# A transformer layer on one NeuronCore: eight of the second FFN weight's eleven chunks as seven block products in two passes

**Trace summary.** How to read it: one execution, slowest core, us unless ns; L and a number is a source line. 1 busy time by engine, 2 the same in 40 slices (tenths; PEclk the granted TensorE clock), 3 DMA queues, 4 the chain that set the end, 5 groups by cost and what they waited for, 6 DMA issues and landing times.

```text
span 839.5 us, 10301 instructions
## 1 busy us (share of the span) xinstructions
PE 829.2 (99%) x3943; PEld 693.0 (83%) x3943; DVE 509.3 (61%) x864; ACT 353.8 (42%) x560; POOL 27.0 (3%) x75
## 2 busy tenths in 40 slices
PE   9999999999999999999999999999999999999996
PEld 6888889788888888888888988888888888888885
DVE  5459899887789888685653976434333433222237
ACT  6564656775555536524422632222222222211122
POOL 1610000000000000000000001000000000000000
PEclk9999999999999999999999999999999999999998
DMA  7462122112222121222262214222222222222202
GB/s 227 154 237 89 54 97 101 51 51 101 69 82 78 73 101 55 97 101 85 69 249 99 100 53 162 92 97 100 100 100 100 100 100 101 100 101 101 97 4 101
DMA packets 16248, 84.51 MB, mean 101 GB/s; under 512 B 1856, under 2 KB 4164, under 8 KB 7632
## 3 DMA queue, kind: packets, MB, share of 16 engines
q1 hardware_dynamic: 13904, 76.89, 25.7%
q0 software_dynamic: 2016, 6.86, 2.5%
q10 hardware_dynamic: 288, 0.20, 0.1%
HBM read 81.82 MB, written 2.13 MB: 100 GB/s over the span
## 4 chain that ended last, share of the span: by engine, by line
PE 86%; DVE 10%; ACT 2%; issue 1%; DMA 0%; DVEq 0%; ACTq 0%
PE bank L1380 55%; PE bank L1634 19%; PE bank L1439 3%; PE bank L1697 2%; PE bank L1556 2%; DVE sel L980 2%; DVE w_all L903 2%; PE bank L1543 2%; DVE top L978 1%; DVE probsT L1082 1%; ACT w_all L553 1%; PE bank L1518 1%; PE bank L1520 1%; DVE probs L1085 1%; DVE probs L1069 1%
## 5 line engine op out<-in xcount | busy, mean ns | idle before, releaser
L1380 PE MATMUL bank<-x_hi,w_all 128*128 128x512 f32 x1392 | 335.4, 390 | 0.0
L1380 PEld LDWEIGHTS bank<-x_hi,w_all 128*128 128x128 f32 x1392 | 259.9, 188 | 53.7 <-ACT w_all L553 0.2
L903 DVE TENSOR_TENSOR w_all<-raw,w_all 128x2048 fp32r<-128x2048 f32 x65 | 149.0, 2292 | 128.4 <-ACT w_all L553 105.8
L1380 PE MATMUL bank<-x_lo,w_all 128*128 128x512 f32 x696 | 176.5, 391 | 0.0
L1380 PEld LDWEIGHTS bank<-x_lo,w_all 128*128 128x128 f32 x696 | 129.3, 188 | 26.1
L553 ACT ACTIVATE w_all<-raw 128x2048 fp32r<-128x2048 f32 x45 | 86.4, 1919 | 94.6 <-PE bank L1634 85.5
L1634 PE MATMUL bank<-w_all,h_hi 128*128 128x512 f32 x352 | 96.7, 389 | 0.0
L1634 PEld LDWEIGHTS bank<-w_all,h_hi 128*128 128x128 f32 x352 | 66.0, 188 | 13.8 <-DVE w_all L1315 0.2
L1634 PE MATMUL bank<-w_all,h_lo 128*128 128x512 f32 x176 | 56.8, 389 | 0.0
L842 ACT ACTIVATE h_hi<-swi 128x512 f32 (+1 forms) x22 | 13.9, 632 | 94.2 <-DVE swi L1292 94.2
L572 ACT ACTIVATE gates<-bank 128x512 f32<-128x512 f32 x30 | 17.9, 597 | 71.6 <-PE bank L1380 64.2
(11 more groups left out here) (285 smaller groups left out, 945.9 us busy)
## 6 DMA issues: line engine op xcount, KB each, us to landing
raw<-in_stream SPq DMA_DIRECT2D x67, 1024.0 KB, 4.8
resid<-in_x POOLq DMA_DIRECT2D x1, 2048.0 KB, 10.8
xraw<-in_xT SPq DMA_DIRECT2D x6, 256.0 KB, 5.0
out<-result SPq DMA_DIRECT2D x3, 512.0 KB, 2.6
bias_b<-bias_vectors POOLq DMA_DIRECT2D x1, 1024.0 KB, 9.4
bias_a<-bias_vectors POOLq DMA_DIRECT2D x1, 1024.0 KB, 12.3
ln_g<-in_g POOLq DMA_DIRECT2D x2, 512.0 KB, 8.0
ln_b<-in_b POOLq DMA_DIRECT2D x2, 512.0 KB, 9.2
```

Source lines behind the costliest of these rows:

```text
L903: dve.tensor_tensor(lo, raw[:, s, :], hi.bitcast(f32), ALU.subtract).then_inc(lo_ready, 1)
L1380: ins = pe.matmul(dst, lhs[a](k), rhs[b](k), start=n == 0, stop=n == n_all - 1)
```

**Starting point.**

| | before |
|---|---|
| median of 3 runs | 840.84 us (840.82 to 840.88) |
| the profiled execution: own time / span | 841.28 us / 839.5 us |
| TensorE (PE) busy | 829.2 us, 99% of the span, 3943 matmuls |
| VectorE (DVE) busy | 509.3 us, 61% |
| ScalarE (ACT) busy | 353.8 us, 42% |
| DMA, whole span | 84.51 MB, mean 101 GB/s |
| mean granted TensorE clock | 0.997 |
| share of the chain that ended last, by engine | PE 86%, DVE 10%, ACT 2% |

**Computes.**

```python
h = silu(x @ w_ffn_in[:, :D_FF]) * (x @ w_ffn_in[:, D_FF:])   # 512 x 2816
x = layer_norm(ALPHA * x + h @ w_ffn_out)                     # w_ffn_out: 2816 x 1024
```

**Patch.** The first eight chunks of the second weight become a 2 x 2 block product: rows split into the chunk's two tiles, columns into halves of 512, and the hidden layer into two row tiles and two halves of 256 tokens. Seven products of 2 x 3 matmuls (two token tiles, three parts) replace eight: 42 matmuls a chunk where there were 48. The first pass over the eight chunks does four products, the second pass loads the same chunks again and does three, with 1536 of the 2048 columns; then come the last three chunks as before. For these:

- VectorE forms sums of weight blocks (three of 512 columns a chunk in the first pass, two in the second) ahead of the high part.
- VectorE and ScalarE form sums of hidden blocks in the first eight pairs; those of the second pass are stored to a tensor in device memory and loaded again (`g_back`) on GpSimd's queue.
- A third weight buffer, `spare`, takes every third load from the fifth load on.
- ScalarE copies the seven finished products out of PSUM, and VectorE adds them to the residual in twelve additions of 128 x 1024.

```diff
 N_CHUNKS = FOUT0 + FT // 2
+BLOCKED = 8
+N_LOADS = N_CHUNKS + BLOCKED
+PLAIN0 = FOUT0 + 2 * BLOCKED
+FIRST_PASS = ((2, 1, (4, 5)), (1, 0, (6, 7)), (0, 3, (0, 1)), (3, 2, (2, 3)))
+SECOND_PASS = ((0, 0, (4, 5)), (2, 2, (6, 7)), (1, 1, (0, 1)))
+ADDS = ((0, 0, 0, 1, True), (1, 0, 0, 1, False), (1, 1, 1, 1, True), (2, 0, 0, 1, False), (2, 1, 0, 1, True),
+        (3, 0, 0, -1, False), (3, 0, 1, 1, True),
+        (4, 1, 0, 1, False), (4, 1, 1, -1, False), (5, 0, 1, 1, False), (5, 1, 1, 1, False), (6, 1, 1, 1, False))
 
...
+    h_hi4, h_lo4 = [h[:].rearrange("p t (b n) -> p (t b) n", b=2) for h in (h_hi, h_lo)]
+    mixed = at("mixed", R + 80 * K, [P, 5, 256], f32)
+    g_hi = at("g_hi", R + 85 * K, [P, 3, 256], f32r)
+    g_lo = at("g_lo", R + 116 * K, [P, 3, 256], f32r)
+    g_back = at("g_back", 0, [P, 5, 2, 3, 256], f32r)
+    spare = at("spare", R + 112 * K, [P, CHUNK_COLS], f32)
+    kept = [at(f"kept{i}", R + 4 * K * j + 44 * K * lo, [P, 2, 512], f32)
+            for i, (j, lo) in enumerate(((3, 0), (3, 1), (4, 0), (4, 1), (5, 0), (5, 1), (6, 0)))]
...
+            if q < 2:
+                return raw[:, 1 - q], raw_loaded[1 - q], 16 * ((FOUT0 + q) // 2)
+            i, turn = (1, 0, 2)[(q - 2) % 3], (q - 2) // 3
+            if i == 2:
+                return spare, spare_loaded, 16 * (turn + 1)
+            return raw[:, i], raw_loaded[i], 16 * ((FOUT0 + 1 - i) // 2 + turn + 1)
+        def width_of(q):
+            return 1536 if BLOCKED <= q < 2 * BLOCKED else CHUNK_COLS
+        def g_parts(j):
+            if j < 5:
+                return g_back[:, j, 0], g_back[:, j, 1]
+            return h_hi4[:, 4 * (j - 5):4 * (j - 5) + 3, :], h_lo4[:, 4 * (j - 5):4 * (j - 5) + 3, :]
 
...
+            with sp.Fori(4, FOUT0 + 1, 2) as c:
                 for j in range(2):
 
                     sp.wait_ge(lo_ready, c - 2 + j)
                     sp.dma_start(raw[:, j, :], stream[bass.ds(c + j, 1)].rearrange("a p n -> p (a n)")).then_inc(raw_loaded[j], 16)
+            for q in range(1, N_LOADS - FOUT0):
+                place, loaded, _ = raw_of(q)
+                if q == 4:
+                    sp.wait_ge(h_lo_ready, FT)
+                else:
+                    sp.wait_ge(lo_ready, FOUT0 + q - (2 if q < 4 else 3))
+                sp.dma_start(place[:], stream[FOUT0 + q - (BLOCKED if q >= BLOCKED else 0)]).then_inc(loaded, 16)
...
+                pool.wait_ge(g_lo_ready, p + 1)
+                for i, part in enumerate((g_hi, g_lo)):
+                    pool.dma_start(g_dram[2 * p + i], part[:]).then_inc(g_stored, 16)
...
+            pool.wait_ge(up_done, FT)
+            for j in range(BLOCKED):
+                if j >= 5:
+                    pool.wait_ge(ffn_chunk_done, j - 4)
+                for i, part in enumerate(g_parts(j)):
+                    pool.dma_start(part, g_dram[2 * j + i]).then_inc(g_loaded[j], 16)
 
 
...
+                if not plain:
+                    act.wait_ge(hidden_ready, 2 * p + 2)
+                    act.wait_ge(mixed_ready, p + 1)
+                    act.activation(h_hi4[:, bass.ds(4 * p, 3), :], mixed[:, 0:3, :], ACT.Copy)
+                    act.activation(h_hi4[:, bass.ds(4 * p + 3, 1), :], swi4[:, 3:4, :], ACT.Copy).then_inc(h_hi_ready, 2)
+                    if not first:
+                        act.wait_ge(g_stored, 32 * p)
+                    act.activation(g_hi[:, 0:2, :], mixed[:, 3:5, :], ACT.Copy)
+                    act.activation(g_hi[:, 2:3, :], swi4[:, 0:1, :], ACT.Copy).then_inc(g_hi_ready, 1)
+                    return
...
+            def take(first, homes):
+                for i, pair in enumerate(homes):
+                    if i < len(homes) - 1:
+                        act.wait_ge(part_done, first + i + 1 - (first > 0))
+                    else:
+                        act.wait_ge(ffn_chunk_done, BLOCKED * (1 + (first > 0)))
+                    for a in range(2):
+                        copy = act.activation(kept[first + i][:, a, :], banks[pair[a]][:], ACT.Copy)
+                    copy.then_inc(part_taken, 1)
+            for q in range(1, N_LOADS - FOUT0 - 1):
+                place, loaded, count = raw_of(q)
+                if q < 2 * BLOCKED:
+                    act.wait_ge(sums_ready, q + 1)
+                else:
+                    act.wait_ge(loaded, count)
+                wait_used(act, FOUT0 + q - 2)
+                s = slice(0, width_of(q))
+                act.activation(parts_of(FOUT0 + q)[0][:, s], place[:, s], ACT.Copy).then_inc(hi_ready, 1)
+                if q == BLOCKED:
+                    take(0, [pair for _, _, pair in FIRST_PASS])
+                if q == 2 * BLOCKED:
+                    take(len(FIRST_PASS), [pair for _, _, pair in SECOND_PASS])
+            place, loaded, count = raw_of(N_LOADS - 1 - FOUT0)
+            act.wait_ge(loaded, count)
+            wait_used(act, N_LOADS - 3)
...
 
-            def ffn_pair(p, parity, first=False, early=False):
+            def block_sums(q):
+                place, loaded, count = raw_of(q)
+                w11, w12, w21, w22 = [place[:, 512 * i:512 * (i + 1)] for i in range(4)]
+                dve.wait_ge(loaded, count)
+                if q < BLOCKED:
+                    step(dve.tensor_tensor(w12, w11, w22, ALU.add))
+                    step_wait()
+                    step(dve.tensor_tensor(w11, w21, w11, ALU.subtract))
+                    step_wait()
+                    dve.tensor_tensor(w21, w21, w22, ALU.add).then_inc(sums_ready, 1)
+                else:
+                    step(dve.tensor_tensor(w21, w12, w22, ALU.subtract))
+                    step_wait()
+                    dve.tensor_tensor(w12, w11, w12, ALU.add).then_inc(sums_ready, 1)
...
+                if plain and p == PAIRS - 1:
+                    block_sums(0)
                 low(2 * p + (FIN0 + 2), FIN0 % 2)
...
                     dve.scalar_tensor_tensor(swi[:, j, :], swi[:, j, :], 0.5, banks[4 * parity + 2 + j][:], ALU.mult,
                                              ALU.mult).then_inc(hidden_ready, 1)
+                if not plain:
+                    dve.wait_ge(hidden_ready, 2 * p + 2)
+                    e1, e2, o1, o2 = [swi4[:, i:i + 1, :] for i in range(4)]
+                    dve.tensor_tensor(mixed[:, 0:1, :], e1, o2, ALU.add)
+                    dve.tensor_tensor(mixed[:, 1:2, :], o1, o2, ALU.subtract)
+                    dve.tensor_tensor(mixed[:, 2:4, :], swi4[:, 0:2, :], swi4[:, 2:4, :], ALU.add)
+                    dve.tensor_tensor(mixed[:, 4:5, :], e2, e1, ALU.subtract).then_inc(mixed_ready, 1)
+                    dve.wait_ge(mixed_ready, p + 1)
+                    dve.wait_ge(g_hi_ready, p + 1)
+                    dve.tensor_tensor(g_lo[:, 0:2, :], mixed[:, 3:5, :], g_hi[:, 0:2, :].bitcast(f32), ALU.subtract)
+                    dve.tensor_tensor(g_lo[:, 2:3, :], e1, g_hi[:, 2:3, :].bitcast(f32), ALU.subtract).then_inc(g_lo_ready, 1)
+                    dve.wait_ge(h_hi_ready, 2 * p + 2)
+                    dve.tensor_tensor(h_lo4[:, bass.ds(4 * p, 3), :], mixed[:, 0:3, :],
+                                      h_hi4[:, bass.ds(4 * p, 3), :].bitcast(f32), ALU.subtract)
+                    dve.tensor_tensor(h_lo4[:, bass.ds(4 * p + 3, 1), :], o2,
+                                      h_hi4[:, bass.ds(4 * p + 3, 1), :].bitcast(f32), ALU.subtract).then_inc(h_lo_ready, 2)
+                    return
...
-            for c in range(FOUT0, N_CHUNKS - 2):
-                low(c + 1)
-            end = (N_CHUNKS - 1) % 2
+            def add_part(n):
+                part, i, j, sign, first = ADDS[n]
+                v = resid[:, 2 * i:2 * i + 2, 512 * j:512 * (j + 1)]
+                dve.wait_ge(part_taken, part + 1)
+                step_wait()
+                if first:
+                    step(dve.scalar_tensor_tensor(v, v, ALPHA, kept[part][:], ALU.mult, ALU.add))
+                else:
+                    step(dve.tensor_tensor(v, v, kept[part][:], ALU.add if sign > 0 else ALU.subtract))
+            block_sums(1)
+            dve.wait_ge(x1_scaled, TOK)
+            for q in range(1, N_LOADS - FOUT0 - 1):
+                if q + 1 < 2 * BLOCKED:
+                    block_sums(q + 1)
+                hi, lo = parts_of(FOUT0 + q)
+                s = slice(0, width_of(q))
+                dve.wait_ge(hi_ready, FOUT0 + q)
+                dve.tensor_tensor(lo[:, s], raw_of(q)[0][:, s], hi[:, s].bitcast(f32), ALU.subtract).then_inc(lo_ready, 1)
+                if BLOCKED < q < 2 * BLOCKED:
+                    add_part(q - BLOCKED - 1)
+            for n in range(BLOCKED - 1, len(ADDS)):
+                add_part(n)
...
-                        for tok in (2, 3, 0, 1):
-                            if j == 0 and kk == 0 and tok == 0:
+                        for tok in (1, 2, 3, 0) if k0 else (2, 3, 0, 1):
+                            if k0 and j == 0 and kk == 0 and tok != 1:
```

(98 more changed lines are left out.)

**Effect.** The edit cost 0.53% of the run time.

The changed kernel took 845.62 us (844.91 to 846.09, 4 runs) against 840.86 us (840.82 to 841.09) of the kernel before: a ratio of 1.0053, 95% interval 1.004 to 1.0065. It is 4.8 us slower, though it runs 48 matmuls fewer. The profiled execution took 845.9 us, its span 844.1 us.

A forecast was written before the change was run, and what follows sets the result against it. It took TensorE to bound this stretch, with waits for VectorE and loads after the change: 840.8 - 10.9 + 3.6 + 5 + 3.5 + 2 + 0.5 = 844.5 us, range 839.5 to 849, chance of slower 0.76.

The forecast's parts named there:

- 48 matmuls at 0.227 us are saved, 10.9 us: Second FFN product: leaving out 6 of 48 matmuls in each of eight chunks removes 10.9 us.
- Chunk 1 is late by 3.6 us: First pass: VectorE, free only at 714.7 us, readies chunk 1 at 721.4; chunk 0 ends at 717.8: 3.6 us lost.
- Chunk 2 is late by 4 us: First pass: chunk 3's load and sums precede chunk 2's low part; ready 730.9 against 726.9, 5 to 6 lost if reload slows it.
- The lower clock costs about 2 us: TensorE's granted clock may fall in the predicted gaps, as after its last product, costing about 2 us more.
- VectorE's pace costs 3.5 us in the second pass: Second pass: VectorE needs 4.6 us a chunk against TensorE's 4.1, some 3.5 us over the pass.
- The pairs ahead cost at most 0.5 us: Pairs ahead of the second product: they have slack, with 0.5 us allowed for them.
- The tail is unchanged: Kernel's tail: no change in time, so no term in the sum.

**Why the prediction was right.**

The prediction was 844.5 us, slower than before; 845.62 us were measured. The main cause of the slowdown: the seven-product form saves 10.9 us of matmuls, but it feeds TensorE for 5.4 us a chunk instead of 10.9, and at the start of the first pass VectorE and the load behind it could not make chunks 1 and 2 ready in that time. TensorE waited 3.1 and 5.3 us and then ran 1.7 and 2.7 us longer at half its clock. With nothing changed but VectorE's order for one chunk (its low part ahead of the next chunk's block sums, so that it no longer waits for the next chunk's load) the kernel took 841.4 us, level with the 841.3 us of the kernel before: the loss was gone. With VectorE's order as it was and the reload left out (the reload brings back the second pass's left sides, the sums of hidden blocks that were stored to device memory), the kernel took 840.4 us against 841.5.

Point by point:

- *48 matmuls at 0.227 us are saved, 10.9 us.* The pace held wherever TensorE was fed: at the full clock 24 matmuls took 5.44 us, in the first pass 120 in a row 27.2 us.
- *Chunk 1 is late by 3.6 us, since VectorE comes to its sums only after the hidden layer.* It was 3.06 us. The forecast came close for a partly wrong reason: not only VectorE's two sets of sums set the time, but also ScalarE's high part, which ran beside the second set (717.7 to 719.6 us). With chunk 1's sums formed ahead of the last hidden tiles, beside the better order and a later reload, the gap fell to 1.56 us and the kernel by another 2.6 us; what was left of the gap ran through ScalarE, whose table load of 1.28 us stood ahead of the high part.
- *Chunk 2 is late by 4 us, 5 to 6 if the reload slows its neighbour's load.* The way was right, the size too small. TensorE stood idle for 5.27 us; counted as the prediction counts, from the time at which chunk 1 would have ended at the full clock (721.97 + 5.44 = 727.41), chunk 2 started 7.2 us late (734.58). The prediction's own terms gave 3.9 us (721.4 + 4.8 + 2.2 + 2.3 is 730.7 and not 730.9), and it allowed the load 1 to 2 us more; the load of chunk 3 took 8.2 us instead of 4.8, 3.4 more. That the reload did this is shown: with the reload left out (the second pass then uses other left sides) the load took 4.77 us, the gap was 2.12 us, and the kernel took 840.4 us. Order and contention thus meet in one wait, and mending either takes the loss away (4.7 and 5.9 us). Together with chunk 1's sums ahead (2.6 us) they gave 11.2 us, less than the 13.2 of the three added.
- *The lower clock costs about 2 us.* It cost 4.4 us of TensorE's time, 1.7 and 2.7 us. Of the first 1.7 us little lay on the chain, since chunk 2 had to wait for its low part anyway (they stand within the 7.2 us above); what answers to the forecast is the 2.7 us. The forecast took the fall of the clock from the kernel's end, where TensorE has nothing more to do, and left open whether gaps of this length would bring it; they did.
- *VectorE's pace costs 3.5 us in the second pass.* This term was mis-sized. The whole second pass lost 1.3 us. VectorE needed 4.13 us a chunk, not 4.6 (the prediction's own terms, 1.4 + 1.8 + 1.2 + 0.1, give 4.5), against TensorE's 4.08:

```profile
776.74 1.75 DVE L1468 TENSOR_TENSOR w_all<-spare,w_all 128x1536 fp32r<-128x1536 f32 x1
778.41 1.22 DVE L1458 TENSOR_TENSOR resid<-resid,kept 128x1024 f32<-128x1024 f32 x1
779.55 0.69 DVE L1390 TENSOR_TENSOR raw<-raw 128x512 f32<-128x512 f32 x1
780.27 0.69 DVE L1392 TENSOR_TENSOR raw<-raw 128x512 f32<-128x512 f32 x1
780.88 1.75 DVE L1468 TENSOR_TENSOR w_all<-raw,w_all 128x1536 fp32r<-128x1536 f32 x1
```

  In these rows of the changed kernel's VectorE (start us, length us), an instruction that needs nothing from the one before it starts 0.08 us before that one's recorded end, so that starts differ by 1.67, 1.14, 0.72 and 0.61 us, 4.14 in sum. The prediction had added up rounded lengths and then waits. VectorE's pace thus costs 0.05 us a chunk, some 0.4 us over the pass; the rest of the 1.3 us lies around two short waits of TensorE, 0.27 us ahead of the pass's second chunk and 0.36 us behind its last.
- *The pairs ahead cost at most 0.5 us.* Their one wait was 0.3 us. The product started 0.9 us later in this execution, but of the six edited kernels, which have the same pairs, four started it at 712.4 to 712.6 us and two at 713.3, so that is no fixed cost of the change.
- *The tail is unchanged.* It was: from the end of TensorE's part in the chain of waits to the end of the span both kernels took 12.6 us.

The errors had opposite signs: 2.2 us too much for the second pass, 2.2 too little for chunk 2 and 0.7 for the clock, with smaller ones on either side. The sum, 844.5 us, fell 1.1 us short of 845.6. The mechanism was foreseen; that the sum came so near is in part luck.

On the load: the Trainium skill, "DMA: Bandwidth & Descriptors", section "Queues, rings and completion order", says that each DMA engine takes turns, packet by packet, between the queues that hold work for it. The trace agrees that the two queues share the engines: the weight load and the reload come from two queues, and the load took 8.2 us beside it, 4.8 without. The turns themselves show in no row here.

What stays of the loss: with chunk 2's low part and chunk 1's sums formed earlier and the reload left out, the kernel took 835.0 us against 841.5, and about 4.5 us of the saving were still missing. In its profiled execution, where 5.1 us were missing, the product started 0.9 us later, the first pass had gaps of 1.56 and 0.44 us (2.5 us counted from the time at which the next matmul would have followed), and the second pass took 34.0 us instead of 32.7. What set the time of the start is open.

**What to carry to other kernels.**

When a change makes TensorE's share of each chunk shorter, compare the new share with the whole time that a chunk takes to become ready, at the first chunks above all: there the buffers are fewest and the engines still hold work of the stage before. VectorE takes its operations in their order and stood idle for 8.27 us ahead of a low part that could have run: put an operation that waits for a transfer behind those whose inputs are there. And when data goes out and comes back, look at which loads its return will share the DMA engines with: moving it later moved most of the wait to the second pass (844.2 us), while a better order of work took the loss away (841.4 us).

**What the runs showed of the hardware.**

- The length of a gap alone did not decide whether TensorE's granted clock fell. It fell to 0.50 with gaps of 3.06 and 5.27 us, and in edited kernels with gaps of 2.12 us (the reload left out) and 1.93 us (the reload moved later); it stayed at 1.00 behind gaps of 1.56 us and of 2.81 us (chunk 2's low part formed earlier). Nor was the moment the same: with the gap of 3.06 us it fell when TensorE had been at work again for 1 us, with that of 5.27 us inside the gap. A gap's price can show in the matmuls behind it: 1.7 and 2.7 us here.
- With two queues busy the core moved 420 GB/s over 8 us (722 to 730 us), all of it from device memory. The Trainium skill, "DMA: Bandwidth & Descriptors", section "Bandwidth", gives about 358 GB/s as a core's share of the memory when both cores of a pair stream, 435 GB/s for the ports, and 425 GB/s as measured on one core alone. The trace agrees with the last two: 420 GB/s, with one core in use, lies above the share and close to the ports' figure.
- Back-to-back VectorE instructions that don't wait for each other overlapped by about 0.08 us each in the second pass of the changed kernel, so 1.75 us of length took 1.67 us of VectorE's time.
